# Value projections of attention and GLA as three products of rounded halves

## What was changed

The value weights of attention and GLA become three more tiles each (`av0` to `av2`, `gv0` to `gv2`) in the list of split tiles, which grows from 22 to 28 a layer. A value unit waits for its three tiles and adds three products of rounded halves per step; both of its units (one per 128 tokens) read the same tiles, so their homes are held until the second is done. The three tiles of a value weight lie in neighbouring homes: for GLA they are homes 2, 3, 4 and one product covers 384 columns; for attention they are homes 3, 4, 0, and each product is done as one of 256 and one of 128 columns. The places at which ScalarE rounds and VectorE subtracts are moved to suit.

```diff
-SPLIT = [n for unit in UNITS for n in unit if WIDTH.get(n, P) == P and type(n) is str]
-SPLIT_UNIT = [next(u for u, unit in enumerate(UNITS) if n in unit) for n in SPLIT]
+THIRDS = {"av": ("av0", "av1", "av2"), "gv": ("gv0", "gv1", "gv2")}
+for _n, _tiles in THIRDS.items():
+    for _i, _m in enumerate(_tiles):
+        CHUNK_OF[_m], COL_OF[_m] = CHUNK_OF[_n], _i * P
+SPLIT, SPLIT_UNIT = [], []
+for _u, _unit in enumerate(UNITS):
+    for _n in THIRDS[_unit[0]] if _unit[0] in THIRDS else _unit:
+        if _n not in SPLIT and _n != "gd":
+            SPLIT.append(_n)
+            SPLIT_UNIT.append(_u + 1 if _n in THIRDS["av"] + THIRDS["gv"] else _u)
 NSP = len(SPLIT)
 HIGHS = 5
-ROUND_AFTER = {0: (5, 6), 1: (7, 8), 2: (9, 10), 3: (11,), 4: (12,), 6: (13, 14, 15), 8: (16, 17), 10: (18, 19),
-               11: (20, 21)}
+ROUND_AFTER = {0: (5, 6), 1: (7, 8), 2: (9, 10), 3: (11,), 4: (12, 13), 5: (14, 15), 7: (16, 17), 9: (18, 19, 20),
+               10: (21, 22), 11: (23, 24), 12: (25, 26), 14: (27,)}
...
                 if unit[0] in ("av", "gv"):
-                    c = CHUNK_OF[unit[0]]
-                    loaded(pe, LAYER0[l] + c)
-                    w = wslot(LAYER0[l] + c, AW)
+                    n = SPLIT.index(THIRDS[unit[0]][0])
+                    pe.wait_ge(S("tile_split"), l * NSP + n + 3)
+                    w_low = wslot(LAYER0[l] + CHUNK_OF[unit[0]], AW, ring_low)
                     t = unit[1]
+                    at = n % HIGHS
+                    runs = ((0, 3),) if at + 3 <= HIGHS else ((0, HIGHS - at), (HIGHS - at, 3))
                     for k in range(KB):
-                        last = mm(b[:, 0:AW], uT[:, k, t * P:(t + 1) * P], w[:, k, :], start=(k == 0),
-                                  stop=(k == KB - 1))
+                        for lo, hi in runs:
+                            i2 = (n + lo) % HIGHS
+                            o = b[:, lo * P:hi * P]
+                            w = tile_high[:, i2:i2 + hi - lo, k, :], w_low[:, k, lo * P:hi * P]
+                            for x, y in ((0, 0), (0, 1), (1, 0)):
+                                last = mm(o.rearrange("p (a c) -> p a c", c=P) if y == 0 else o,
+                                          (u_high, u_low)[x][:, k, t * P:(t + 1) * P], w[y],
+                                          start=(k + lo + x + y == 0), stop=(k == KB - 1 and x == 1),
+                                          skip_group_check=True)
...
-                split_tiles(l, 12)
+                split_tiles(l, 12, 13)
                 rotate(0)
                 rotate(1)
-                split_tiles(l, 13, 14, 15)
+                split_tiles(l, 14, 15)
...
                 tt(tmpA[:, :, :], kk[:, :, :], kk[:, :, :], ALU.mult).then_inc(S("kk2_ready"), 1)
+                split_tiles(l, 16, 17)
...
                 last.then_inc(S("rk_ready"), 1)
-                split_tiles(l, 16, 17)
+                split_tiles(l, 18, 19)
...
-                split_tiles(l, 18, 19)
+                split_tiles(l, 20, 21)
                 soft_max(0)
                 soft_max(1)
-                split_tiles(l, 20, 21)
+                split_tiles(l, 22, 23, 24)
...
                     soft_scale(h)
                     if h < 4:
                         soft_max(h + 2)
+                    if h == 1:
+                        split_tiles(l, 25, 26)
+                    elif h == 2:
+                        split_tiles(l, 27)
```

More of the change, by code:

```diff
@@ L317, in moe_turn, with wslot @@
             return 16 * (c // MRING + 1) + (16 * (MOE0 // RING) if c % MRING < RING else 0)
-        def wslot(j, w):
-            return ring[:, j % RING, 0:KB * w].rearrange("p (k c) -> p k c", k=KB)
+        def wslot(j, w, x=ring):
+            return x[:, j % RING, 0:KB * w].rearrange("p (k c) -> p k c", k=KB)
         def slot(s):
```

## The program it belongs to

```python
for layer in range(2):
    u = rms_norm(h, mix_norm_g[layer])
    proj = u @ w_in[layer]                   # one product for all mixers, 1024 -> 3600 columns
    y_rwkv, y_att, y_gla = parts of proj     # 4 heads, 6 heads, 6 heads of 64
    o_rwkv = rwkv7_group(y_rwkv, ...)
    o_att = dilated_attention_group(y_att)   # q, k, v of 384 columns each
    o_gla = gla_group(y_gla)                 # q, k, v of 384 columns each, gate, output gate
    h = h + concat(o_rwkv, o_att, o_gla) @ w_out[layer]
    u = rms_norm(h, ffn_norm_g[layer])
    h = h + (swiglu(u) if layer == 0 else top-2-of-8 experts(u))
return rms_norm(h, final_norm_g)
```

## Where the time went without the edit

| | before |
|---|---|
| median of 3 runs | 1716.43 us (1713.92 to 1716.71) |
| the profiled execution: its own time | 1716.49 us |
| its span in the trace | 1714.7 us |
| mean granted TensorE clock | 0.982 |
| TensorE (PE) busy | 1652.6 us, 96% |
| VectorE (DVE) busy | 1258.6 us, 73% |
| ScalarE (ACT) busy | 1007.9 us, 59% |
| share of PE in the chain that ended last | 94% |
| share of that chain on L456, the value products | 2% |
| share of that chain on L469, the products of rounded halves | 7% |

### Its profile

The page is one execution under the profiler, slowest core; times in us unless marked ns, Lnnn a source line. Parts: engine busy times, 40 slices in busy tenths (PEclk is TensorE's granted clock), DMA queues, the critical chain, the costliest instruction groups (busy, mean ns, idle before and its releaser), DMA issues.

```text
span 1714.7 us, 29381 instructions
## 1 busy us (share of the span) xinstructions
PE 1652.6 (96%) x11822; PEld 1489.8 (87%) x11822; DVE 1258.6 (73%) x1793; ACT 1007.9 (59%) x1584; POOL 42.7 (2%) x85
## 2 busy tenths in 40 slices
PE   5999979999899999999999999999999999999997
PEld 5888869999887787999999999999999999999996
DVE  5745435555555553798988998988998988988996
ACT  3533233433344321677777777777777777777775
POOL 0004000000000310000000000000000000000000
PEclk8998999999999999899999999999999999999999
DMA  6431033454343102599999999999999999999992
GB/s 234 165 118 38 1 110 116 183 183 182 146 161 111 62 1 86 222 373 361 364 345 333 361 355 365 355 348 342 361 361 370 354 340 350 354 360 358 352 363 103
DMA packets 40959, 430.81 MB, mean 251 GB/s; under 512 B 4944, under 2 KB 5072, under 8 KB 6016
## 3 DMA queue, kind: packets, MB, share of 16 engines
q1 hardware_dynamic: 40784, 428.89, 66.9%
q0 software_dynamic: 48, 0.13, 0.1%
HBM read 427.95 MB, written 1.05 MB: 250 GB/s over the span
## 4 chain that ended last, share of the span: by engine, by line
PE 94%; DVE 4%; ACT 1%; issue 0%; DMA 0%; POOL 0%; SPq 0%; DVEq 0%; ACTq 0%
PE bank L943 37%; PE bank L957 18%; PE bank L829 8%; PE bank L469 7%; PE bank L840 4%; PE bank L765 3%; PE bank L456 2%; PE bank L1012 1%; PE bank L569 1%; PE bank L555 1%; PE bank L565 1%; PE bank L441 1%; PE bank L994 1%; PE bank L923 1%; DVE ring_low L1551 1%; PE bank L659 0%
## 5 line engine op out<-in xcount | busy, mean ns | idle before, releaser
L943 PE MATMUL bank<-w_high,x_low 128*96 128x256 f32 x1792 | 502.1, 280 | 0.0
L943 PE MATMUL bank<-w_high,x_high 128*96 128x256 f32 x1792 | 501.2, 280 | 0.5 <-DVE ring_low L1955 0.5
L1955 DVE TENSOR_TENSOR ring_low<-ring,w_high 128x1024 fp32r<-128x1024 f32 x256 | 301.3, 1218 | 26.1 <-ACT w_high L1407 24.9
L943 PEld LDWEIGHTS bank<-w_high,x_high 128*96 128x96 f32 x1792 | 290.3, 162 | 16.3 <-DVE ring_low L1955 0.6
L943 PEld LDWEIGHTS bank<-w_high,x_low 128*96 128x96 f32 x1792 | 290.1, 162 | 0.0
L943 PE MATMUL bank<-ring_low,x_high 128*96 128x256 f32 x1024 | 287.7, 281 | 0.0
L1407 ACT ACTIVATE w_high<-ring 128x1024 fp32r<-128x1024 f32 x256 | 256.1, 1054 | 0.0
L1955 DVE TENSOR_TENSOR lent_low<-lent,w_high 128x1024 fp32r<-128x1024 f32 x192 | 225.6, 1215 | 9.1 <-ACT w_high L1407 9.1
L943 PE MATMUL bank<-lent_low,x_high 128*96 128x256 f32 x768 | 215.7, 281 | 0.0
L1407 ACT ACTIVATE w_high<-lent 128x1024 fp32r<-128x1024 f32 x192 | 192.4, 1056 | 0.0
L943 PEld LDWEIGHTS bank<-ring_low,x_high 128*96 128x96 f32 x1024 | 165.7, 162 | 8.7
(11 more groups left out here) (321 smaller groups left out, 3035.5 us busy)
## 6 DMA issues: line engine op xcount, KB each, us to landing
ring<-in_moe SPq DMA_DIRECT2D x128, 1536.0 KB, 8.6
lent<-in_moe SPq DMA_DIRECT2D x96, 1536.0 KB, 8.7
ring<-in_ffn SPq DMA_DIRECT2D x22, 1536.0 KB, 6.6
ring<-in_w_in SPq DMA_DIRECT2D x18, 1536.0 KB, 6.3
ring<-in_w_out SPq DMA_DIRECT2D x4, 1536.0 KB, 6.1
ring<-in_w_out SPq DMA_DIRECT2D x2, 1024.0 KB, 4.8
cst<-in_const SPq DMA_DIRECT2D x1, 1360.5 KB, 9.3
ring<-in_w_in SPq DMA_DIRECT2D x2, 576.0 KB, 3.6
```

Source lines behind the costliest of these rows:

```text
L943: last = mm(bank[4 + par][0:CAP, 0:2 * P], x_parts[e // 2 % 2][x][:, 4 * q + k, e % 2, :], w[y], start=(q + k + x + y == 0), stop=(q == 1 ...
L1955: tt(half(low_slot(c % MRING), q), half(slot(c % MRING), q), w_high[:, c % 2, q, :], ALU.subtract).then_inc(S("low_ready"), 1)
```

## Timing with the edit

About level: a run takes 0.41% more time than it did.

| | before | after |
|---|---|---|
| median | 1716.54 us (10 runs, 1713.92 to 1720.70) | 1723.53 us (10 runs, 1720.79 to 1725.29) |
| ratio, 95% interval | | 1.0041 (1.0032 to 1.0050) |
| profiled execution: own time, span | 1716.49, 1714.7 us | 1723.49, 1721.7 us |
| mean granted clock | 0.982 | 0.982 |

A forecast was written before the change was run, and what follows sets the result against it. The prediction took the chain in both layers' input projections to run almost wholly through TensorE. Products saving 4.7 us and costing 1.8 us, plus 4.6 us of waits, gave +1.7 us: 1718.0 us, range 1712 to 1723 us.

The forecast's parts named there:

- The GLA value units save 4.7 us: Input projections: 24 products of 384 columns at 174 ns, 4.2 us a unit instead of 5.36; four units save about 4.7 us.
- The attention value units cost 1.8 us more: Input projections: each step split into 256 and 128 columns, 5.8 us a unit instead of 5.36; four cost about 1.8 us.
- The waits cost 2.3 us a layer: Around the attention heads: added rounding and subtracting at three sites on the chain costs 2.3 us per layer, 4.6 in all.
- the two sums that the forecast gave to ScalarE: Per layer: two tiles rounded before the first head, about +0.4 us; one ahead of the third head, about +0.8 us.
- the sum given to VectorE: Before the first probabilities: three subtractions on the chain instead of two, +1.1 us.
- The sum is +1.7 us: Whole kernel: -4.7 + 1.8 + 4.6 = +1.7 us, no measurable difference, 1718.0 us.
- The forecast's way to the other side: Attention value units: 128-column products at half the 256-column price, waits vanish in slack; 4 us saved, 1709 us; faster, chance 0.15.
- Nothing after them changes: All work behind the value products: no change, so no term in the sum.
- the tail of its chances: Whole kernel: slower by over 0.2%, chance 0.25, if the new gaps lower the granted clock.

The follow-up runs named there:

- late roundings: The changed kernel with ScalarE rounding tiles 25 and 26 behind the first head's copy of turned probabilities and tile 27 behind the third's: 1716.96 us, ratio 1.0008.

## Review

### Why the prediction was wrong

The forecast was 1718.0 us, no measurable difference, in a range of 1712 to 1723 us. The kernel took 1723.53 us, 7.0 us more than before. **The main cause is the TensorE clock: in layer 1, stretches of halved clock fell on work that the rest waits for, which costs about 4.4 of the 7.0 us.** The other 2.2 us are what the forecast did sum up: new waits of 4.7 us, against products that save 2.5 us. The waits were ScalarE's: it rounds two tiles ahead of the copy of the first attention head's turned probabilities and one ahead of the third's; TensorE waits for those copies. In layer 1 the clock falls right behind the first of these waits. With nothing changed but these roundings set behind the copies, the kernel took 1716.96 us, 1.5 us above the kernel before of the same session instead of 7.0 us. About 2.4 us of that gain is waiting; the rest is the clock.

Point by point:

- *The GLA value units save 4.7 us.* At full clock such a unit takes 4.42 us, forecast 4.2, before 5.36; 3.8 us for the four. The price of 384 columns, drawn between 256 and 512, was 174 ns; it is 184 ns (4.42 us / 24). A small miss.
- *The attention value units cost 1.8 us more.* Three of them take 5.67 us and one 5.48 us, forecast 5.8, before 5.36 and 5.16; about 1.3 us for the four. That a product of 128 columns costs about as much as one of 256 held: 5.67 us / 48 = 118 ns, the mean over both widths. The Trainium skill, page "TensorE: Matmul & The Clock Gate", section "Back-to-back issue gap", says that the spacing of matmuls in a real kernel is set by the weight load and the matmul together. This trace agrees in kind: half the columns did not cost less.
- *The waits cost 2.3 us a layer.* From the scores of the first two heads to unit 15, layer 0 takes 24.10 us instead of 23.65 us although the two GLA units in it save 1.88 us; that is 2.33 us of waits, as forecast. The parts came out too. With ScalarE's roundings moved away the stretch took 22.9 us: the first head's product with the values was done 0.4 us sooner after the scores and the third head's wait was 0.8 us shorter, the two sums that the forecast gave to ScalarE. With VectorE's third subtraction moved as well it took 21.8 us, 1.1 us less, the sum given to VectorE. But they cannot be had in any order: with VectorE's subtraction moved away alone the stretch still took 24.1 us (1724.65 us in all), as ScalarE ends the first wait and VectorE's part stands hidden within it.
- *The sum is +1.7 us.* Without the clock it comes out at -3.8 + 1.3 + 4.7 = +2.2 us. This part was sound. (The forecast's way to the other side, 4.7 and 4 us saved from 1716.4 us, adds up to 1708 us and not to the 1709 us it names; no 128-column product at half price was seen.)
- *"Nothing after them changes".* This is the step that failed: the forecast put the time of all work behind the value products at no change. The work is the same, but its time is not. In layer 1 the first GLA value unit ran mostly at half clock (5.71 us, not 4.41), the inverse lost 1.9 us (eight products in 1.71 us instead of 0.89), and the router 1.2 us in its logits alone. Together that is about 4.4 us; with the +2.2 us it makes 6.6 of the 7.0 us. (Layer 0 in turn gave back 1.0 us of its 1.4 us before layer 1's projections began, and about as much came in small pieces at the start, in the gather and up to the end.) The forecast had the clock only as the tail of its chances ("if the new gaps lower the granted clock", 0.25), with no term in the sum.

What the runs show of the clock's part: it needs no new product. The kernel before, with copies on ScalarE at the same two places, took 1730.94 us, 15.5 us more (5.5 us of it waiting), and its old value unit in layer 1 took 7.05 us instead of 5.36 us. Nor is it tied to the length of a wait alone: the first of the new waits is 2.9 us long in both layers of the changed kernel, and the clock fell behind that of layer 1 and not behind that of layer 0. And a shift by itself moves it: with 2.8 us of extra products ahead in layer 1 the changed kernel, with more to do, took 1722.33 us, no more than without them, while the kernel before with 2.6 us of extra products and no new wait took 4.7 us more. So what the clock takes hangs on where the work lies against its low stretches as well as on the waits. The Trainium skill, page "TensorE: Matmul & The Clock Gate", section "Part 1: The HAM clock gate (the "warmup" mystery)", says that recent activity of TensorE sets its clock and that the point at which it changes is "run-variable", because the chip's watching is not aligned with the start of the kernel. The traces agree: with roundings and one subtraction moved, executions of one and the same kernel took from 1712.32 us (mean clock 0.983) to 1722.37 us (0.976); and the first output product of layer 0, which the extra products of layer 1 leave as it is, took 5.08 us in a profiled execution with them and 3.65 us in one without.

What stays open: with all new waits taken out the kernel still had a median of 1720.71 us, 5.3 us above the kernel before of the same session; in its profiled execution low stretches met the recurrence in both layers (6.20 and 6.17 us instead of 3.65 us). So taking the waits away does not by itself bring the clock's part back. The products by themselves, with every new wait gone, were thus not shown to be a gain, although the stretch that holds the GLA value units was 1.9 us shorter in each layer than before. Why the changed kernel's ten executions all took over 1720 us, while nine of the ten with late roundings took under 1719 us, is described by the traces and not explained by them.

### What to carry to other kernels

An engine that only prepares operands for later can still hold the chain: put its work behind the small copy that another engine is about to wait for, not ahead of it, and when two engines end a wait within a microsecond, take away the later one first. In a kernel with short waits of TensorE all along, a change of a few microseconds moves everything after it against the stretches of low clock; read the granted clock behind every wait, and give a forecast here some 5 us of room either way for it (an estimate from the 10 us between executions of one and the same kernel). Before calling such a small difference the worth of an edit, run a version that only shifts the same work by some microseconds.

### What the runs showed of the hardware

- A shift is not neutral: 2.6 us of extra products in the kernel before cost 4.7 us, and 2.8 us of them in the changed kernel cost nothing.
- Two kernels can have the same mean granted clock (0.982) and the same time at the lower clock (47.8 us from 130 us on) and yet lie 7 us apart: it counts on which work the low stretches fall.
- Fewer waits can go with more time: the version with the fewest (21.8 us in the stretch from the scores to unit 15, against 22.9 us) had a median 3.8 us higher, with a group of sixteen products at 6.20 us instead of 3.65 us.
- Rounded products: 118 ns per product for 256 columns and, mixed with 128-column ones, the same on average; 184 ns for 384 columns.
